# A hybrid GLA, SSD and MoE block on one core: the SSD group's transpositions, y products and copies in another order

**Profile.** One profiled execution on the slowest core, in us unless ns is written; L12 is line 12 of the kernel. 1 busy time (PEld: TensorE's weight loads), 2 busy tenths in 40 slices (PEclk: granted clock), 3 DMA queues, 4 the chain that ended last, 5 costly groups with the idle time before them and its releaser, 6 DMA issues.

```text
span 2004.5 us, 27027 instructions
## 1 busy us (share of the span) xinstructions
PE 1953.7 (97%) x9802; PEld 1573.5 (78%) x9802; DVE 1551.0 (77%) x1497; ACT 1218.9 (61%) x1065; POOL 244.7 (12%) x175
## 2 busy tenths in 40 slices
PE   8999999999999999899999999999999999999998
PEld 6787777777778888578888888888888888888886
DVE  7555447878864334679899998999989899898987
ACT  6545444635435123357777777777777777777776
POOL 0000204263430000110010000000010010101000
PEclk9999999999999999799999999999999999999999
DMA  5233444354427635489999999999999999999995
GB/s 149 56 95 90 146 115 144 95 179 154 130 65 248 215 95 168 179 328 375 367 376 377 369 386 368 377 370 371 384 371 373 372 375 375 377 379 367 377 363 197
DMA packets 211241, 536.03 MB, mean 267 GB/s; under 512 B 16307, under 2 KB 131413, under 8 KB 174824
## 3 DMA queue, kind: packets, MB, share of 16 engines
q1 hardware_dynamic: 203888, 514.27, 70.3%
q0 software_dynamic: 7056, 20.80, 4.5%
q10 hardware_dynamic: 232, 0.08, 0.0%
HBM read 509.99 MB, written 29.10 MB: 269 GB/s over the span
## 4 chain that ended last, share of the span: by engine, by line
PE 69%; DVE 2%; DMA 1%; issue 1%; ACT 1%; DVEq 0%; ACTq 0%; POOLq 0%
PE ps L1865 35%; PE ps L1925 16%; PE ps L244 4%; PE ps L245 4%; PE ps L246 4%; PE ps L1831 1%; PE ps L1858 1%; PE ps L1898 1%; PE ps L2029 1%; DVE temps L1304 1%; DMA residual_rows<-late_b 0%; PE ps L1778 0%; DMA late_c<-ffn_rows,late_b 0%; DVE w_low L1761 0%; PE ps L1088 0%
## 5 line engine op out<-in xcount | busy, mean ns | idle before, releaser
L1761 DVE TENSOR_TENSOR w_low<-ring_b,w_high 128x2048 fp32r<-128x2048 f32 x192 | 437.4, 2287 | 48.9 <-ACT w_high L1755 46.9
L1761 DVE TENSOR_TENSOR w_low<-ring_a,w_high 128x2048 fp32r<-128x2048 f32 x192 | 436.8, 2287 | 48.4 <-ACT w_high L1755 46.6
L1755 ACT ACTIVATE w_high<-ring_a 128x2048 fp32r<-128x2048 f32 x192 | 368.4, 1920 | 151.1 <-PE ps L1865 115.0
L1755 ACT ACTIVATE w_high<-ring_b 128x2048 fp32r<-128x2048 f32 x192 | 368.5, 1920 | 144.3 <-PE ps L1865 107.5
L1865 PE MATMUL ps<-w_high,rows_high 128*128 128x512 f32 x1024 | 407.1, 398 | 0.9 <-DVE w_low L1761 0.9
L1865 PE MATMUL ps<-w_high,rows_low 128*128 128x512 f32 x1024 | 400.3, 391 | 0.0
L1865 PE MATMUL ps<-w_low,rows_high 128*128 128x512 f32 x1024 | 399.9, 391 | 0.0
L1865 PEld LDWEIGHTS ps<-w_high,rows_high 128*128 128x128 f32 x1024 | 193.2, 189 | 52.6 <-issue 11.5
L1865 PEld LDWEIGHTS ps<-w_high,rows_low 128*128 128x128 f32 x1024 | 192.9, 188 | 41.3
L1865 PEld LDWEIGHTS ps<-w_low,rows_high 128*128 128x128 f32 x1024 | 193.3, 189 | 38.2
L239 DVE TENSOR_TENSOR unit_low<-unit_raw,unit_high 128x1024 fp32r<-128x1024 f32 x108 | 140.8, 1313 | 93.3 <-ACT unit_high L234 93.2
(11 more groups left out here) (386 smaller groups left out, 2825.9 us busy)
## 6 DMA issues: line engine op xcount, KB each, us to landing
ring_a<-in_w SPq DMA_DIRECT2D x192, 1024.0 KB, 7.4
ring_b<-in_w SPq DMA_DIRECT2D x192, 1024.0 KB, 7.5
unit_raw<-in_w_in SPq DMA_DIRECT2D x80, 512.0 KB, 4.1
temps<-cum_rows SPq DMA_DIRECT2D x16, 1024.0 KB, 8.2
unit_raw<-in_w_up_ssd SPq DMA_DIRECT2D x16, 512.0 KB, 4.7
unit_raw<-in_w_up_gla SPq DMA_DIRECT2D x8, 512.0 KB, 3.7
unit_raw<-in_w_out SPq DMA_DIRECT2D x8, 512.0 KB, 3.9
ssd_out_T<-y_high SPq DMA_DIRECT2D x3, 1024.0 KB, 6.5
```

Source lines behind the costliest of these rows:

```text
L1755: nc.scalar.activation(w_hi[:, split_at(it, j)], slot(at, 1)[:, 0, :], ACT.Copy).then_inc(w_hi_ok, 1)
L1761: nc.vector.tensor_tensor(w_lo[:, split_at(it, j)], slot(at, 1)[:, 0, :], w_hi[:, split_at(it, j)].bitcast(F32), ALU.subtract).then_inc(w_ ...
```

**Starting point.**

| what | value |
|---|---|
| median of 3 runs | 2008.29 us (2007.01 to 2009.57) |
| span of the profiled execution | 2004.5 us |
| TensorE matmul busy | 1953.7 us (97%) |
| VectorE busy | 1551.0 us (77%) |
| ScalarE busy | 1218.9 us (61%) |
| GpSimd busy | 244.7 us (12%) |

**Task.**

```python
def ssd_scan(x, dt, a, bm, cm):
    # h_t = exp(dt_t a) h_{t-1} + dt_t x_t B_t^T,  y_t = h_t C_t, in chunks
        cb = jnp.einsum('bign,bjgn->bijg', cc, bc)
        w = cb[..., None] * decay * dtc[:, None]
        y = jnp.einsum('bijgr,bjgrp->bigrp', w, xc)
        y = y + jnp.einsum('bign,bgrpn->bigrp', cc, state) * jnp.exp(cum)[..., None]
        to_end = jnp.exp(cum[:, -1:] - cum) * dtc
        state = state * jnp.exp(cum[:, -1])[..., None, None] + jnp.einsum('bjgn,bjgr,bjgrp->bgrpn', bc, to_end, xc)
...
    y = (ssd_scan(xs, dt_f, a_f, bm, cm)
         + _flip(ssd_scan(_flip(xs), _flip(dt_b), a_b, _flip(bm), _flip(cm)))
         + ssd_d.astype(f32).reshape(SSD_GROUPS, SSD_HPG, 1) * xs)
```

**Patch.** The five batches of transpositions go to five banks (2 to 6), so that no batch waits for an earlier one's copy. Half of the piece n0+3 stands between the transpositions and the product of C and B, the other half after it. The y products of tiles 2 and 3 follow each other, behind the piece n0+4, where that piece and n0+5 used to stand around tile 2. ScalarE does `silu(4)` and `silu(5)` earlier and splits n0+4 between the exponentials. VectorE puts `seg_least(2)`, `seg_least(3)` and `split_low(n0+4)` behind two masks, begins y in pairs, and copies the states ahead of `to_end(1)`. GpSimd does all four x times D ahead of the differences.

```diff
--- before.py
+++ after.py
@@ -250,17 +250,22 @@
 
         def piece(pe, n):
 
-            pe.wait_ge(u_lo, last_unit(n) + 1)
-            if n >= 2:
-                pe.wait_ge(pc_taken, n - 1)
+            piece_part(pe, n, 0, NK).then_inc(pc_ready, 1)
+
+        def piece_part(pe, n, k0, k1):
+
+            if k0 == 0:
+                pe.wait_ge(u_lo, last_unit(n) + 1)
+                if n >= 2:
+                    pe.wait_ge(pc_taken, n - 1)
             t = pieces[n][2]
-            for k in range(NK):
+            for k in range(k0, k1):
                 if quad_of(n) is None:
                     still, moving = (unit_high(n)[:, k, :], unit_low(n)[:, k, :]), (xh[:, k, :], xl[:, k, :])
                 else:
                     still, moving = (xh[:, k, tokens(t)], xl[:, k, tokens(t)]), (four(u_high, k), four(u_low, k))
                 last = three(ps[:, n % 2, :], still, moving, k == 0, k == NK - 1)
-            last.then_inc(pc_ready, 1)
+            return last
 
         def keep_busy(bank, count):
 
@@ -1093,26 +1098,27 @@
                     pe.wait_ge(cv_silu, g * 6 + 4)
                     if g:
                         pe.wait_ge(in_ok, g * 6)
+                elif i == 2 and g:
+                    pe.wait_ge(y_lo_ok, g * 4)
                 elif i == 4:
                     pe.wait_ge(cv_silu, g * 6 + 5)
-                if i >= 2:
-                    pe.wait_ge(xn_ok, g * 5 + i - 1)
                 for c in range(4):
                     src = xcT[:, c, tokens(i)] if i < 4 else xcT[:, 4, tokens(c)]
-                    last = nc.tensor.transpose(ps[:, 2 + i % 2, c * P:(c + 1) * P], src, ident[:])
+                    last = nc.tensor.transpose(ps[:, 2 + i, c * P:(c + 1) * P], src, ident[:])
                 last.then_inc(xn_ps, 1)
-            pe.wait_ge(xn_ok, g * 5 + 4)
+            piece_part(pe, n0 + 3, 0, NK // 2)
+            pe.wait_ge(xn_ok, g * 5 + 2)
             pe.wait_ge(cv_silu, g * 6 + 6)
             for t in range(NT):
                 last = nc.tensor.matmul(ps[:, 3, tokens(t)], xcT[:, 4, tokens(t)], xcT[:, 5, tokens(t)], start=True, stop=True)
             last.then_inc(cb_ps, 1)
-            piece(pe, n0 + 3)
+            piece_part(pe, n0 + 3, NK // 2, NK).then_inc(pc_ready, 1)
             for t in range(NT):
                 pe.wait_ge(m_ok, g * 4 + t + 1)
                 if t >= 2:
                     pe.wait_ge(yi_ok, g * 4 + t - 1)
-                elif g:
-                    pe.wait_ge(y_lo_ok, g * 4)
+                else:
+                    pe.wait_ge(xn_ok, g * 5 + 3 + t)
                 for h in range(HPG):
                     for u in range(2):
                         last = nc.tensor.matmul(ps[half_rows(u), 4 + t % 2, h * HD:(h + 1) * HD], cum_bc[t][:, 0, h, half_rows(u)],
@@ -1120,8 +1126,8 @@
                 last.then_inc(yi_ps, 1)
                 if t == 1:
                     states_pe(0)
-                if 0 < t < 3:
-                    piece(pe, n0 + 3 + t)
+                    piece(pe, n0 + 4)
+            piece(pe, n0 + 5)
             for s in range(NT):
                 for d in range(2):
                     t = step_tiles(s)[d]
@@ -1162,7 +1168,7 @@
                     act.wait_ge(su_ps, g * 6)
                     act.wait_ge(xd_ok, g * 4)
                 dst = x_n[:, i, :] if i < 4 else b_n.rearrange("p t n -> p (t n)")
-                nc.scalar.activation(dst, ps[:, 2 + i % 2, :], ACT.Copy).then_inc(xn_ok, 1)
+                nc.scalar.activation(dst, ps[:, 2 + i, :], ACT.Copy).then_inc(xn_ok, 1)
 
             def decay(t):
                 act.wait_ge(seg_min, g * 4 + t + 1)
@@ -1193,17 +1199,20 @@
             silu(2)
             silu(3)
             piece_take(act, n0 + 2)
+            silu(4)
             keep_x(0)
             keep_x(1)
-            silu(4)
+            silu(5)
             keep_x(2)
             keep_x(3)
-            silu(5)
             keep_x(4)
-            for t in range(NT):
-                decay(t)
+            decay(0)
+            decay(1)
+            split_high(act, n0 + 4)
+            decay(2)
+            decay(3)
             piece_take(act, n0 + 3)
-            for n in range(4, 7):
+            for n in range(5, 7):
                 split_high(act, n0 + n)
             for n in range(4, 7):
                 piece_take(act, n0 + n)
@@ -1260,9 +1269,8 @@
                     pool.wait_ge(y_sq, g * 6)
                 dh = x_gain[:, t, :].unsqueeze(2).broadcast_to([P, HPG, HD])
                 nc.gpsimd.tensor_tensor(by_head(x_D[t % 2]), by_head(x_n[:, t, :]), dh, ALU.mult).then_inc(xd_ok, 1)
-                if t == 2 and g + 1 < GR:
-                    differences(pool, g + 1, 0)
             if g + 1 < GR:
+                differences(pool, g + 1, 0)
                 differences(pool, g + 1, 1)
                 differences(pool, g + 1, 2)
             for s in range(1, NT):
@@ -1379,12 +1387,15 @@
             seg_least(0)
             taps(4)
             taps(5)
-            for t in range(1, NT):
-                seg_least(t)
+            seg_least(1)
+            v.wait_ge(xn_ok, g * 5 + 4)
+            to_end(0)
             v.wait_ge(cb_ps, g + 1)
-            to_end(0)
             masked(0)
             masked(1)
+            seg_least(2)
+            seg_least(3)
+            split_low(v, n0 + 4)
             nc.vector.tensor_tensor(cb_d, cb, ident[:].unsqueeze(1).broadcast_to([P, NT, P]), ALU.mult).then_inc(cb_ok, 1)
             v.wait_ge(cb_ok, g * 3 + 1)
             nc.vector.tensor_reduce(cb_diag, cb_d, AX.X, ALU.add).then_inc(cb_ok, 1)
@@ -1396,16 +1407,15 @@
                                     ALU.add).then_inc(diag_ok, 1)
             masked(2)
             masked(3)
-            split_low(v, n0 + 4)
             y_begin(0)
+            y_begin(1)
             split_low(v, n0 + 5)
-            y_begin(1)
             split_low(v, n0 + 6)
             y_begin(2)
+            y_begin(3)
+            states(0)
+            to_end(1)
             split_low(v, n0 + 7)
-            y_begin(3)
-            to_end(1)
-            states(0)
             split_low(v, n0 + 8)
             carried(1)
             states(1)
```

**After the run.** Change in run time: -0.4%.

The kernel takes 2000.84 us after the change (median of 6 runs, 1997.09 to 2002.95) against 2008.72 us before (median of 6, 2006.81 to 2009.57): the ratio is 0.996, 95% interval 0.9948 to 0.9971, some 7.9 us less. The profiled execution has a span of 1996.1 us (2004.5 before).

What follows compares the result with a forecast made beforehand. The prediction took TensorE to bound the kernel in the SSD groups; 6 us of removed waits plus 1.5 us from joined y products minus 2 us of new waits gave 5.5 us less, 2003.0 us, range 1998.5 to 2007.5.

Steps and rivals of the forecast that it cites:

- frame: In the SSD groups TensorE bounds the kernel; only its own waits and restarts count, and savings there move the rest forward.
- Waits of the transpositions and of the product of C and B: TensorE's waits for ScalarE's copies and the silu go: 4.8 us over three groups, about 6 us over four.
- Which part of the front: Five banks remove 2.9 us of transposition waits; the half piece covers the 1.9 us wait for the silu.
- Joined y products: On TensorE, two batches of 1.15 us become one of 2.08, with one restart less: 1.5 us saved in all.
- New waits for masks and low part: TensorE, earlier by about 1.5 us, waits for VectorE before y products and piece n0+4: 0.5 us a group, 2 in all.
- The net of 5.5 us: Over the whole kernel: 6 + 1.5 - 2 = 5.5 us less.
- States, x times D and GpSimd's order off the path: Copies of states, x times D and the order on GpSimd lie off the path; no size given.
- The way to a slower kernel: VectorE's chain becomes the limit: TensorE stands 3 us each group, 12 us waits against 7.5 savings, 2013 us; slower 0.10.

**Why the prediction was right, and where its sizes were off.**

The forecast was 2003.0 us, a net of 5.5 us less than before, with 1998.5 to 2007.5 as the range; measured are 2000.84 us, 7.9 less. Half of its frame holds: what the groups lose on TensorE (8.4 us in the profiles) moves everything behind them, to the end. The other half, that only TensorE's own waits and restarts count, does not: in three of the four groups of the kernel before, the second batch of y products already came when VectorE's low part let it come.

The main cause: TensorE no longer stands between the first transposition and the first y product (10.46 us before, 8.72 after in a middle group, 8.26 us over the four), and this stays gained only because ScalarE and VectorE in the same change bring the low part of the next weights, those of the piece n0+4, 1.44 to 1.78 us earlier in each group. The second batch of y products comes 9.4 us behind the first y product or 5.7 us behind the end of that low part, whichever is later; before, the two were at most 0.6 us apart, so both had to move.

The two halves were run apart, on the same chip as a kernel before of 2008.54 us. With only the front changed (five banks, earlier silus, half a piece ahead of the product of C and B) the kernel took 2012.89 us; with everything but the front it took 2005.31 us; with the front and VectorE's order, but the y products of tiles 2 and 3 apart and the later order as before, 2002.41 us. Between the first and the last of these, 10.5 us, lie only VectorE's order up to the low part (the low part and two predicated copies in other places, the two products of `to_end(0)` ahead of a wait) and ScalarE's place for the high part; a part of it is TensorE's clock, which in the profile of the front alone fell three times behind the waits, 4.8 us together. With those waits filled by matmuls without use the front alone took 2009.67 us against 2009.32 before on the same chip: by itself it brings nothing.

- Waits of the transpositions and of the product of C and B: I summed the recorded idle times to 6 us. Measured are 8.26. This term was mis-sized in two ways. Recorded idle is 0.30 + 0.44 + 0.38 = 1.12 us a group, but the stretch lost 1.74: each of the three stops also cost some 0.2 us around the idle time (the first matmul behind a stop takes 0.50 us in the rows, the others 0.39). And in the last group the profile before holds a fall of TensorE's clock to near half behind two waits of 1.07 and 1.12 us, 1.6 us in this stretch that the rows of idle time don't show. Without the fall the term would be some 6.7 us. Of those 1.6 us only some 0.2 reached the second batch of y, as VectorE's low part ended at 16.86 us of that group anyway.
- Which part of the front: the forecast gave the banks 2.9 of 4.8 us of waits and the half piece 1.9. On the chip they don't add up. With two banks and the half piece kept the groups took 1.1 us more than after; with five banks and the piece whole 3.2 us more, of which 1.6 are another fall of the clock. Either one alone brings most of the gain of the pair (about 3.0 and 2.6 of 4.2 us): five banks alone bring TensorE sooner to a product whose input isn't ready, where it waited 0.60 to 1.67 us, and both together bring it sooner to VectorE's low part.
- Joined y products: 1.5 us forecast, 0.37 us in each of four groups measured, 1.5 us. Right. Two batches of 1.15 us against one of 2.08 make 0.22 us of it; where the rest lies was not followed.
- New waits for masks and low part: 2 us forecast, 1.3 us measured, and in other places than I put them: nothing in groups 2 and 3, 0.30 us in the first and 1.09 us in the last. Without the fall of the clock in the last group of the profile before it would be next to nothing, by an estimate from these rows: TensorE would have waited there before, too. This is the step that failed, in two readings. The forecast took the 1.7 us of waits for low parts as this piece's. Only 0.24 and 0.29 us of them stand ahead of n0+4; the other two, of 0.57 us, stand ahead of another piece at 373.08 and 453.94 us and are there after the change as well. And it took VectorE to be as late as before, counting two predicated copies against the low part. They stood ahead of it before, too; what left its way were two masks (2.34 us together) and four small steps on the diagonal of C times B (1.8 us), of which 2.0 us turned into waits for ScalarE. So the low part came 1.78 us earlier in a middle group, where TensorE came 1.74 us earlier.
- The net of 5.5 us was short of 7.9 by two terms, not one. As profiled the waits on the front gave 2.3 us more than forecast and the new waits cost 0.7 less; with the fall of the clock taken out it is 0.7 and 2.0.
- States, x times D and GpSimd's order off the path: right. With them undone and the y products apart the four groups took 1.38 us more, which is all accounted for by the y products.
- The way to a slower kernel was told as VectorE becoming the limit, with 3 us of waiting in each group, at 2013 us. With only the front changed the kernel took 2012.89 us, by a little over 2 us of waiting in each group for the low part. The limit is the one told, but the number fits by luck: what made that kernel slower than the one before are falls of the clock of 1.6 us each, three in its profile, which the forecast's reasoning did not hold. With the same waits filled it was no slower.

The two waits for low parts in the profile before that were counted as this piece's and are another's:

```profile
373.08 0.50 PE L244 MATMUL ps<-unit_high,xn_high 128*128 128x512 f32 x1 [0.57 <-DVE unit_low L239]
...
453.94 0.50 PE L244 MATMUL ps<-unit_high,xn_high 128*128 128x512 f32 x1 [0.57 <-DVE unit_low L239]
```

**What to carry to other kernels.**

Where TensorE is the bound and stops for short times, a stop is worth more than its idle time in the profile: add the restart, and look at the granted clock of the next microseconds. Before crediting a removed wait, follow TensorE to its next wait and ask whether that releaser moves too; here the same front made the kernel 4.4 us slower by itself (0.3 us with its waits filled), and was worth 4.2 us in the groups with VectorE's new order. Where two engines release the same product within half a microsecond of each other, taking time from one of them gains at most the distance between them: write down both ends, and move both. More buffers and ready work put ahead of a late input (here half a piece, 12 matmuls) each led only to the next wait, so their worths overlap: measure them one by one and together.

**What the runs showed of the hardware.**

In these profiles a stop of about 2 us can bring TensorE from its upper clock level of 2.4 GHz to the lower, 1.2 GHz: behind waits of 2.10 us the granted clock of the following stretches was 0.51 to 0.63 for some 3.4 us, matmuls of 512 columns then followed each other at 0.43 us in place of 0.23, and 1.6 us were lost. It happened in three of four such waits. Two shorter waits close to each other (1.07 and 1.12 us) did it in one profile and not in another with the same waits. Matmuls without use, filling the wait, kept the clock at 1.00 in all groups and took the time from 1.0018 to 1.0001 of the kernel before, about 3.4 us. A lower clock goes with a part of the spread between executions: of 24 executions of the kernel before on one chip, the six of 2010.39 us and more have a mean granted clock of 0.988 or 0.989, the eighteen shorter ones 0.990 or 0.991. Where in those executions the clock was lower no profile shows. The Trainium skill, in "TensorE: Matmul & The Clock Gate", section "What's actually happening", says that the clock has these two levels and follows how busy the engine has lately been; the traces agree, with 0.63 us for a matmul at the lower level and 0.39 at the upper.

Start-up differs between executions: the first transposition of the first group came between 308.87 and 311.99 us in eight profiles, with no change in the code ahead of the groups, so that single spans of kernels are good to some 3 us only, while undisturbed stretches inside them repeat closely (10.46 us from transpositions to first y, three times in one profile and three times in another).
